# Opening a two-block transformer kernel by feature tiles

### What is the reference?

```python
def rms_norm(x, w):
    xf = x.astype(jnp.float32)
    y = xf * lax.rsqrt(jnp.mean(xf * xf, axis=-1, keepdims=True) + EPS)
    return (y * w.astype(jnp.float32)).astype(x.dtype)

def modulate(x, w, shift, scale):
    return rms_norm(x, w) * (1 + scale[:, None, :]) + shift[:, None, :]

def swiglu(h, w13, w2):
    gu = jnp.einsum('bsd,df->bsf', h, w13)
    g, u = jnp.split(gu, 2, axis=-1)
    return jnp.einsum('bsf,fd->bsd', jax.nn.silu(g) * u, w2)

# first_block
c_act = jax.nn.silu(c)
mod = (jnp.einsum('bd,dn->bn', c_act, w_ada[l]) + b_ada[l]).reshape(b, N_SUB, 3, D_MODEL)
h = modulate(x, norm_w[l, 0], mod[:, 0, 0], mod[:, 0, 1])
x = x + 0.5 * mod[:, 0, 2][:, None, :] * swiglu(h, ffn_w13[l, 0], ffn_w2[l, 0])
...
```

### What does the change do?

x arrives already turned, in four loads of two feature tiles. The modulation matrix is laid out by output tile: the load praw[k] holds all that shift and scale of feature tile k need. The squares of all eight tiles are summed over tiles and features in one group of eight float32 matmuls. The first norm and the first three projections (slots 0, 1, 2) go on tile by tile: on TensorE, each tile's nine products are followed by the rows matmuls of the tile two further on, and the turn of the next tile stands between them. One weight slot is loaded behind praw[0] and two behind praw[1]. bias_one holds one plus the bias of the scale. The other edits rename and join semaphores.

```diff
-        def halves_pe(pe, us, ks):
-            for k in ks:
-                w = slice(k * P, (k + 1) * P)
-                pe.wait_ge(nh_done, k + 1)
-                for u in us:
-                    slot_ready(pe, S_FFN1 + u)
-                    pe.matmul(ps[:, u, :], wh[:, u, w], hH[:, k, :], start=k == 0, stop=False)
-                    pe.matmul(ps[:, u, :], wl[:, u, w], hH[:, k, :], start=False, stop=False)
-                pe.wait_ge(nl_done, k + 1)
-                for u in us:
-                    last = pe.matmul(ps[:, u, :], wh[:, u, w], hL[:, k, :], start=False, stop=k == KD - 1)
-                    if k == KD - 1:
-                        last.then_inc(slot_done, 1)
+        def first_high_pe(pe, u, k):
+            w = slice(k * P, (k + 1) * P)
+            slot_ready(pe, S_FFN1 + u)
+            pe.wait_ge(nh_done, k + 1)
+            pe.matmul(ps[:, u, :], wh[:, u, w], hH[:, k, :], start=k == 0, stop=False)
+            pe.matmul(ps[:, u, :], wl[:, u, w], hH[:, k, :], start=False, stop=False)
+        def first_low_pe(pe, u, k):
+            w = slice(k * P, (k + 1) * P)
+            pe.wait_ge(nl_done, k + 1)
+            last = pe.matmul(ps[:, u, :], wh[:, u, w], hL[:, k, :], start=False, stop=k == KD - 1)
+            if k == KD - 1:
+                last.then_inc(slot_done, 1)
         ROWS_AT = (5, 7)
-        def rows_pe(pe, half, g):
-            pe.wait_ge(s_praw[4 * half + g], 16)
-            for q in range(4):
-                v, k = q // 2, 2 * g + q % 2
-                last = pe.matmul(ps[32 * q:32 * q + 32, ROWS_AT[half], :], cwide[:, k, :], praw[:, 8 * half + k, v * T:v * T + T],
-                                 start=g == 0, stop=g == 3, skip_group_check=True, tile_position=(0, 32 * q))
-            if g == 3:
-                last.then_inc(s_rows, 1)
-        def turn_rows_pe(pe, half):
-            pe.wait_ge(s_copied, half + 1)
-            if half:
-                pe.wait_ge(ada_r, 2)
-            for c in range(4):
-                last = pe.matmul(ps[:, 6, 8 * half + 2 * c:8 * half + 2 * c + 2], prow[:, half, c * P:(c + 1) * P], pick_row[:, :],
+        def rows_pe(pe, k):
+            pe.wait_ge(s_praw[k], 16)
+            if k >= 2:
+                pe.wait_ge(s_copied, k - 1)
+            for c in range(KD):
+                q = c % 4
+                last = pe.matmul(ps[32 * q:32 * q + 32, ROWS_AT[k % 2], 0:2 * P], cwide[:, c, :], praw[:, k, c, :],
+                                 start=c < 4, stop=c >= 4, skip_group_check=True, tile_position=(0, 32 * q))
+            last.then_inc(s_rows, 1)
+        def turn_rows_pe(pe, k):
+            pe.wait_ge(s_copied, k + 1)
+            for v in range(2):
+                last = pe.matmul(ps[:, 6, 4 * k + 2 * v:4 * k + 2 * v + 2], prow[:, k % 2, v * P:(v + 1) * P], pick_row[:, :],
                                  start=True, stop=True, skip_group_check=True)
             last.then_inc(ada_t, 1)
         def first_pe(pe):
             pe.wait_ge(ffn_mul, 1)
-            halves_pe(pe, (0, 1), range(4))
-            for g in range(4):
-                rows_pe(pe, 1, g)
+            first_high_pe(pe, 0, 0)
+            first_low_pe(pe, 0, 0)
+            rows_pe(pe, 1)
             turn_rows_pe(pe, 1)
-            halves_pe(pe, (2,), range(4))
-            halves_pe(pe, (0, 1), range(4, KD))
-            halves_pe(pe, (2,), range(4, KD))
+            warm_pe(pe, 4)
+            for u in range(1, 3):
+                first_high_pe(pe, u, 0)
+                first_low_pe(pe, u, 0)
+            rows_pe(pe, 2)
+            for k in range(1, KD):
+                first_high_pe(pe, 0, k)
+                if k + 1 < KD:
+                    turn_rows_pe(pe, k + 1)
+                for u in range(1, 3):
+                    first_high_pe(pe, u, k)
+                for u in range(3):
+                    first_low_pe(pe, u, k)
+                if k + 2 < KD:
+                    rows_pe(pe, k + 2)
             pe.wait_ge(ffn_mul, 2)
             gemm(pe, ps[:, 3, :], S_FFN1 + 3, 0, 6, hH, hL).then_inc(slot_done, 1)
...
-            sp.dma_start(xin[:, :, 0:T], xd[:, 0:T].rearrange("(a p) d -> p a d", p=P)).then_inc(s_x, 16)
-            sp.dma_start(xin[:, :, T:], xd[:, T:].rearrange("(a p) d -> p a d", p=P)).then_inc(s_x2, 16)
-            for d in range(8):
-                sp.dma_start(praw[:, 2 * d:2 * d + 2, :], ada[2 * d:2 * d + 2].rearrange("u p n -> p u n")).then_inc(s_praw[d], 16)
-                for u in range(RING) if d == 3 else ():
+            for c in range(4):
+                sp.dma_start(xT[:, 2 * c:2 * c + 2, :], xd[:, 2 * c:2 * c + 2, :]).then_inc(s_x[c], 16)
+            for k in range(KD):
+                sp.dma_start(praw[:, k, :, :].rearrange("p (u c) n -> p u (c n)", u=2), ada[2 * k:2 * k + 2].rearrange("u p n -> p u n")).then_inc(s_praw[k], 16)
+                for u in ((0,), (1, 2), (), (), (), (), (), ())[k]:
                     sp.dma_start(raw[:, u, :], ws[u]).then_inc(loaded[u], 16)
-            sp.wait_ge(s_x2, 16)
-            sp.dma_start(cst[:, 2:, :], constd[:, 2:, :]).then_inc(s_x2, 16)
+            sp.dma_start(cst[:, 2:, :], constd[:, 2:, :]).then_inc(s_cst, 16)
...
         def first_square(k):
-            return nt[:, k % 2, :] if k < KD - 1 else sq[:, :]
+            return (nt[:, 0, :], nt[:, 1, :], sq[:, :], acc[:, :])[k % 4]
         def warm_pe(pe, n):
             for _ in range(n):
-                pe.matmul(ps[:, 2, 0:P], const("ident"), const("ones"), start=True, stop=True)
-        def rows_act(act, half):
-            act.wait_ge(s_rows, half + 1)
-            act.activation(prow[:, half, :], ps[:, ROWS_AT[half], :], ACT.Copy).then_inc(s_copied, 1)
+                pe.matmul(ps[:, 3, 0:P], const("ident"), const("ones"), start=True, stop=True)
+        def rows_act(act, k):
+            act.wait_ge(s_rows, k + 1)
+            if k >= 2:
+                act.wait_ge(ada_t, k - 1)
+            act.activation(prow[:, k % 2, :], ps[:, ROWS_AT[k % 2], 0:2 * P], ACT.Copy).then_inc(s_copied, 1)
         @block.scalar
         def _(act):
...
             act.preload_act_table_set(EXP_LN)
             act.wait_ge(setup, 1)
             for k in range(KD):
-                act.wait_ge(xt_t, k + 1)
-                if k >= 2:
-                    act.wait_ge(acc_step, k)
-                act.activation(first_square(k), ps[:, k % 4, :], ACT.Square).then_inc(sq_done, 1)
-                if k % 2 == 0:
-                    act.activation(xT[:, k, :], ps[:, k % 4, :], ACT.Copy).then_inc(xt_c, 1)
-            inv_rms_act(act, 0, 4)
+                act.wait_ge(s_x[k // 2], 16)
+                if k >= 4:
+                    act.wait_ge(acc_step, k - 3)
+                act.activation(first_square(k), xT[:, k, :], ACT.Square).then_inc(sq_done, 1)
+            act.wait_ge(ms_done, 1)
+            act.activation(rs[:, :], ps[:, 4, :], ACT.Ln, bias=epsc[:, :], scale=1.0 / D).then_inc(rs_step, 1)
             rows_act(act, 0)
+            act.wait_ge(rs_step, 1)
+            act.activation(rs[:, :], rs[:, :], ACT.Exp, scale=-0.5).then_inc(rs_step, 1)
             split_hi(act, 0)
-            split_hi(act, 1)
-            norm_high_act(act, 0, mod[:, 0:8], range(4), between=lambda e: split_hi(e, 2))
-            rows_act(act, 1)
-            norm_high_act(act, 0, mod[:, 0:8], range(4, KD))
+            for k in range(KD):
+                norm_high_act(act, 0, mod[:, 0:8], (k,))
+                if k == 1:
+                    split_hi(act, 2)
+                if k + 1 < KD:
+                    rows_act(act, k + 1)
+                if k == 0:
+                    split_hi(act, 1)
             ffn_act(act, 0, S_FFN1, 0)
...
-            pe.wait_ge(s_x, 16)
             for k in range(KD):
-                if k == 4:
-                    pe.wait_ge(s_x2, 16)
-                if k >= 4:
-                    if k % 2:
-                        pe.wait_ge(acc_step, k - 2)
-                    else:
-                        pe.wait_ge(xt_c, k // 2 - 1)
-                for a in range(4):
-                    last = pe.transpose(ps[:, k % 4, a * P:(a + 1) * P], xin[:, a, k * P:(k + 1) * P], const("ident"))
-                last.then_inc(xt_t, 1)
-            pe.wait_ge(s_cact, 3)
-            for g in range(3):
-                rows_pe(pe, 0, g)
-            norm_pe(pe, 0, 4)
-            warm_pe(pe, 5)
-            rows_pe(pe, 0, 3)
-            warm_pe(pe, 3)
+                pe.wait_ge(sq_done, k + 1)
+                last = pe.matmul(ps[:, 4, :], const("ones"), first_square(k), start=k == 0, stop=k == KD - 1)
+                last.then_inc(acc_step if k < KD - 1 else ms_done, 1)
+            pe.sem_inc(acc_step, 1)
+            pe.wait_ge(s_cact, 6)
+            rows_pe(pe, 0)
+            warm_pe(pe, 4)
             turn_rows_pe(pe, 0)
-            warm_pe(pe, 15)
+            warm_pe(pe, 12)
             ffn_pe(pe, 0, S_FFN1, 0)
...
-        def first_gain_dve(dve, half):
```

(147 more changed lines are left out.)

4 lines of the change are left out of this document (removed).

### What did one profiled run look like?

One profiled execution on the slowest core, in us unless ns is written; L12 is line 12 of the kernel. 1 busy time (PEld: TensorE's weight loads), 2 busy tenths in 40 slices (PEclk: granted clock), 3 DMA queues, 4 the chain that ended last, 5 costly groups with the idle time before them and its releaser, 6 DMA issues. The chain is left out here.

```text
span 2268.9 us, 38485 instructions
## 1 busy us (share of the span) xinstructions
PE 2231.3 (98%) x14870; PEld 1849.6 (82%) x14870; DVE 1473.1 (65%) x1956; ACT 940.6 (41%) x1546; POOL 448.5 (20%) x539
## 2 busy tenths in 40 slices
PE   7999999999999999999999999999999999899998
PEld 5888888687788888888888888888888887688887
DVE  5766543766445766644557777767677678757767
ACT  4232322654433422233434555444544555552234
POOL 0111000020000111100034444333334344111102
PEclk9999999999999999999999999999999999999999
DMA  8776643221233666633221212212112111222222
GB/s 313 246 232 219 197 148 102 79 84 58 68 102 98 222 218 228 216 116 103 93 74 49 64 49 67 66 57 66 57 57 63 60 61 63 62 84 94 92 93 75
DMA packets 70340, 255.07 MB, mean 112 GB/s; under 512 B 7600, under 2 KB 7856, under 8 KB 70192
## 3 DMA queue, kind: packets, MB, share of 16 engines
q1 hardware_dynamic: 52048, 186.87, 26.0%
q0 software_dynamic: 18144, 66.08, 8.7%
HBM read 250.83 MB, written 2.10 MB: 111 GB/s over the span
## 5 line engine op out<-in xcount | busy, mean ns | idle before, releaser
L327 DVE TENSOR_TENSOR wl<-raw,wh 128x1024 fp32r<-128x1024 f32 x331 | 418.2, 1264 | 403.4 <-ACT wh L322 400.2
L331 PE MATMUL ps<-hH,wh 128*128 128x512 f32 x1640 | 652.4, 398 | 4.2 <-issue 2.1
L333 PE MATMUL ps<-hH,wl 128*128 128x512 f32 x1640 | 639.6, 390 | 0.0
L332 PE MATMUL ps<-hL,wh 128*128 128x512 f32 x1640 | 638.5, 389 | 0.0
L322 ACT ACTIVATE wh<-raw 128x1024 fp32r<-128x1024 f32 x331 | 348.2, 1052 | 224.6 <-PE ps L333 220.7
L331 PEld LDWEIGHTS ps<-hH,wh 128*128 128x128 f32 x1640 | 308.0, 188 | 70.6 <-issue 7.8
L333 PEld LDWEIGHTS ps<-hH,wl 128*128 128x128 f32 x1640 | 307.8, 188 | 66.1
L332 PEld LDWEIGHTS ps<-hL,wh 128*128 128x128 f32 x1640 | 308.2, 188 | 61.5 <-issue 1.4
L741 POOL DMA_DIRECT2D araw<-in_ada x120 | 63.7, 531 | 720.4 <-DVE aacc L755 386.7
L2088 POOL TENSOR_TENSOR XR<-XR,fp 128x512 f32<-128x512 f32 x112 | 148.5, 1326 | 288.1 <-ACT KQ L1766 233.9
L755 DVE SCALAR_TENSOR_TENSOR aacc<-araw,cols,aacc 128x1024 f32<-128x1024 f32 x115 | 147.5, 1282 | 9.2 <-DVE aacc L755 1.2
(11 more groups left out here) (416 smaller groups left out, 3665.4 us busy)
## 6 DMA issues: line engine op xcount, KB each, us to landing
raw<-in_ws SPq DMA_DIRECT2D x331, 512.0 KB, 3.5
araw<-in_ada POOLq DMA_DIRECT2D x120, 512.0 KB, 4.8
praw<-in_ada SPq DMA_DIRECT2D x8, 1024.0 KB, 16.4
xin<-in_x SPq DMA_DIRECT2D x2, 1024.0 KB, 6.8
out_x<-xout SPq DMA_DIRECT2D x3, 512.0 KB, 2.6
cin<-in_ctx POOLq DMA_DIRECT2D x1, 1024.0 KB, 5.2
mask<-in_mask POOLq DMA_DIRECT2D x1, 512.0 KB, 3.6
traw<-in_dfts POOLq DMA_DIRECT2D x1, 512.0 KB, 3.8
```

The lines of the kernel that those rows point to most:

```text
L327: dve.tensor_tensor(wl[:, j, :], raw[:, j, :], wh[:, j, :].bitcast(F32), ALU.subtract).then_inc(lo_ready, 1)
L331: pe.matmul(o, a_hi, b_hi, start=start, stop=False, **kw)
L332: pe.matmul(o, a_hi, b_lo, start=False, stop=False, **kw)
L333: return pe.matmul(o, a_lo, b_hi, start=False, stop=stop, **kw)
```

### How fast was the old version?

| | |
|---|---|
| time, median of 3 runs | 2272.19 us (2272.06 to 2272.2) |
| span of the profiled execution | 2268.9 us |
| PE busy | 2231.3 us (98%) |
| DVE busy | 1473.1 us (65%) |
| ACT busy | 940.6 us (41%) |
| first product of projection 0 | starts at 28.06 us |
| last product of projections 0 to 2 | starts at 50.76 us |
| first product of slot 3 | starts at 51.19 us |

### What was expected?

The opening up to slot 3 sets the end: products from 24.5 us, 22.5 us of TensorE work from 27.2 us plus 1.5 us waits, then 2.4 us open, put slot 3 2.4 us later: 2274 us, range 2267.5 to 2279.5.

### Faster or slower?

The edit hardly moved the run time (+0.32%).

The changed kernel takes 2279.58 us (median of 5 runs, 2278.29 to 2280.54), the kernel before 2272.06 us in the same comparison (2271.46 to 2272.2). The ratio is 1.0032, 95% interval 1.0021 to 1.0043: slower by 7.5 us, 0.08 us above the forecast range. The profiled execution took 2278.29 us, the shortest of the five, with a span of 2276.6 us against 2268.9.

What follows compares the result with a forecast made beforehand.

Steps and rivals of the forecast that it cites:

- What bounds the opening: Up to slot 3, a chain of arrivals, copies and matmuls; TensorE is busy behind it, so its shift is about the end's.
- The early norm: In the opening, eight float32 matmuls sum the squares; the mean square stands near 14.7 us, six us earlier than before.
- The serial stretch: Behind the mean square: first row, copy, turn, tile, three 1.2 us weight splits; third tile's rows near 27.2 us.
- The loop: TensorE from 27.2 us: 63 products 14.2, six rows 5.5, six turns 2.8, waits 1.5 us; ends near 51.2 us.
- The common end: The first three projections end together, leaving about 2.4 us open ahead of slot 3, which starts near 53.6 us.
- The strongest way to slower: TensorE works little between 17 and 27 us, its clock falls, products run at half speed: about 2281 us; slower 0.21.

### Why was the prediction right in its mechanism and short in its size?

The main cause of the loss of 7.5 us is the order of TensorE's work ahead of the fourth weight slot (a slot is one block of 128x1024 weights; the first three are multiplied tile by tile in the opening). The tile-by-tile opening starts the first product 6.3 us earlier (21.76 against 28.06 us), but needs 36.4 us from there to the fourth slot's first product, where the old opening needed 23.1. Of these 13.3 us, 4.5 are waits of TensorE (5.55 against 1.06 us); the others are its own work: the rows and turns of seven tiles instead of four, fillers, and changes between kinds of matmul. With the row matmuls of three tiles back ahead of the products and the third projection's last products behind the loop (and, to match, fewer fillers and another order on ScalarE), the rest of the change kept, the kernel took 2272.78 us. The old one took 2271.82 us beside it; the difference is within the noise, whose upper end is 0.13%.

- **What bounds the opening.** Forecast: a shift of the fourth slot's start is the shift of the end. Right: that start moved by 7.0 us and the span by 7.7. In eight traces the span less the moment at which VectorE starts on the low part of the fifth slot's weights is 2211.7 to 2213.0 us.
- **The early norm.** Forecast: the mean square stands at 14.7 us, six us earlier, with the first x 1.3 us earlier than before. No row shown ahead of the forecast gives that 1.3. Measured: the activation that reads the mean square starts at 16.83 us, 4.1 us earlier than before. The first x was read at 7.53 us, no earlier, and the first two of the eight sums took 3.34 us where a later pair took 1.88. This is partly chance: in two other traces with the same opening x was read at 6.44 and 6.63 us, and the activation started at 15.77 and 16.10 us.
- **The serial stretch.** Forecast: the rows of the third tile at 27.2 us. Measured: 29.89 us; 2.1 of the 2.7 us come from the late norm, 0.6 from the stretch itself. Of the 9.1 us from the first product to the loop, nine products are 2.1 us; 2.7 us are waits of TensorE, 2.2 of them for the low parts of the second and third slot, which VectorE makes between the tiles, one after the other.
- **The loop.** Forecast: 24.0 us from the third tile's rows to the last product, 1.5 us of it waits. Measured: 25.8 us (29.89 to 55.65), 0.35 us of it a wait. A pass takes 3.84 us: 2.03 for its nine products, 1.01 for the rows, 0.47 for the turn and 0.33 for changes between kinds of matmul. The products and turns were priced right. The rows, priced from a block of four, cost 0.1 us a tile more one by one. The changes, about 2.3 us over the loop, stood at nothing in the sum; and 1.2 us too much had been put down for waits. So the loop is bounded by TensorE's own work. The old kernel did the rows of four tiles ahead of its first product, where it waited for transfers anyway, and paid 5.27 us for rows and turns of the other four in one block (34.70 to 39.97 us). With the rows of three tiles ahead of the products, the first product came 5.6 us later and the kernel took 2273.95 us, 5.4 us nearer to the old one.
- **The common end.** Forecast: 2.4 us of an open wait, since all three projections end together. Measured: 2.53 us. With the third projection's last four tiles moved behind the loop the wait was gone and the kernel took 2277.44 us, 2 us less; with the rows ahead as well, the same move was worth 1.2 us (2273.95 to 2272.78). Neither gain is clear of the intervals by itself. The size of the wait was forecast right.
- **The strongest way to slower.** It was put as a fall of the clock between 17 and 27 us that slows the products by microseconds. The granted clock stayed at 1.00 there and fell later, from 59 to beyond 62 us, behind the wait of 2.53 us. It is not the cause in the traces: with the same wait and no fall, the fifth slot started the same 1.37 us after VectorE began its low part. VectorE, not TensorE, sets that start.

So the step that failed is a size and not the mechanism: the fourth slot was forecast at 53.6 us and came at 58.19. Of the 4.6 us, 2.7 are the serial stretch with its late norm (29.89 for 27.2), 1.8 the loop (25.8 for 24.0), and 0.1 the common end. A further 0.4 us arose by the fifth slot: VectorE waited 0.48 us for modulation data. Their loads start only when the last tile's gain is made (52.68 us, before 41.59), but that alone does not explain the wait: in the kernel with the rows of three tiles ahead and many fillers they start at 52.80 us, and there was none. The forecast of no change beyond 0.2% was therefore wrong, the loss being 0.32%; that the time came within 0.1 us of the range's upper end was the width of the range and not its centre, which was missed by 5.6 us.

The part of the change that turns x beforehand and sums on TensorE is not the main fault: alone in the old kernel it gave 2272.74 us, against 2271.8 us for the old kernel beside it, a difference within the noise. It gained nothing either: in its trace the first product came 2.3 us later than in the old kernel, with 2.6 us of fillers between its row matmuls, where the old kernel has 1.2.

Left open: single executions of the changed kernel, of the form with the third projection late and of the form with fillers in the wait spread by 2 to 5 us. Only one execution of each has a trace, and in all three it is the fastest, so what the slower ones lost is not seen. The 5.4 us of the rows ahead stand against 3.8 us in the spans of the two traces. How these 5.4 us divide between the place of the rows, the fillers and the order on ScalarE was not measured.

### What carries over to other kernels?

An early first product is worth only what TensorE can go on with. If an engine waits for transfers at the start, put its side work (here the row matmuls) into that wait, and let the main work run without it; count the engine's own work from the moment at which it no longer waits.

When several results share a ring of buffers, let them end one after the other. Three that end together leave the refill of the first one uncovered.

A clock fall costs only what the engine would have used: here the products lost 1.6 us and the next wait took them up. So look at what the next wait was.

### What was not expected of the hardware?

- The first squares' matmuls ran at about half pace: four instructions in 3.34 us (8.30 on), some 0.85 us from one to the next, where later ones follow at 0.43 us. The granted clock in the windows was 1.00 all the time. The Trainium skill, page "TensorE: Matmul & The Clock Gate", section "What's actually happening", says that the lower clock is the state at rest and that activity releases it. The durations agree with that, the granted clock of these windows does not show it. The transposes of before point the same way: 20 in 3.74 us from 7.54 us, and the next eight in 1.09 us. How long it lasts differs from trace to trace: from the first sum to the norm's activation it took 8.5 us in the changed kernel and up to 9.9 us in the others.
- The same wait of 2.53 us ahead of slot 3 was followed by a fall of the granted clock to 0.50 in two traces (the changed kernel, and the form with the rows of three tiles ahead of the products and few fillers) and by none in a third (the same with many fillers). So in this kernel such a wait may or may not cost the clock.
- The layout by output tile halves the width of a row matmul and doubles the count. Each load of the matrix costs TensorE about the same either way: sixteen instructions of 256 columns show 1.07 us, eight of 512 columns show 1.06 to 1.07 us. Rows that run in one block cost a little less a load: 0.91 us with 512 columns (3.64 us for four loads), 0.97 us with 256 (1.93 us for two, with the rows ahead).
- A product that follows a float32 matmul takes 0.33 us to the next one (46.25 to 46.58) instead of 0.23. With two changes of kind in a pass this is about 0.3 us a tile.
- Whether loads of half the size bring the first x earlier is open. The changed kernel read it at 7.53 us with loads of 512 KB, the kernel before at 7.54 us with 1024 KB; but the other traces with 512 KB lie between 6.44 and 7.89 us, and the other with 1024 KB at 8.17 us.
